# Off-diagonal Q*K of a forgetting attention in bursts of 64-row tile pairs, with the decay moved into V, the exponential's bias and a factor on O

## Chip, cores and metric

The kernel runs on all eight cores of one Trainium2 chip. Core c works on sequence c // 2 of the batch; of its sixteen 512-token chunks the two cores of a pair own every second one, and each core projects keys and values for all of them. The metric is device time in microseconds (us) of the slowest core.

## The reference, cut to what matters

```python
h = rmsnorm(x, g_mix_pre)
a_val, a_gate, q, k, v, f_logit = split(h @ w_in)          # 512, 512, 512, 512, 512, 8 columns
u = causal_depthwise_conv(a_val * sigmoid(a_gate), conv_w, conv_b)     # width 31
conv_out = silu(layernorm(u))
log_f = log_sigmoid(f_logit + b_forget)                    # one per token and head
c = cumsum(log_f)                                          # over the sequence
logits = (q . k) * 64 ** -0.5 + c[t] - c[s]                # 8 heads of 64, masked to s <= t
attn = softmax(logits) @ v
x = x + rmsnorm(concat(conv_out, attn) @ w_out, g_mix_post)
h = rmsnorm(x, g_ffn_pre)
x = x + rmsnorm((silu(h @ w_gate) * (h @ w_up)) @ w_down, g_ffn_post)   # d_ff = 2816
```

x is (4, 8192, 1024) float32. Since softmax divides by its own sum, a factor that is common to all keys of one query drops out, and exp(c[t] - c[s]) can be split into a factor of the query and one of the key.

## The kernel before

Activations are transposed: channels on partitions, 512 tokens (one chunk) in the free dimension, bf16 matmuls, float32 sums. There are 16 chunks (`NCH`); the core owns the odd ones (`NOWN` = 8). Three streams of work share TensorE:

- The projections (`p_stream`, `p_kv`, `p_own`): for each chunk the norm, K (`kp`, eviction `kev`), V (`vp`, `vev`), the forget logits (`fl`, `lg`); for an owned chunk also Q, the gates, the convolution and its layernorm. K, V and Q go to scratch in HBM (`stk`, `stv`, `stq`).
- The attention (`a_stream`): for each owned chunk j and each head, a sweep over the keys.
- The output projection and FFN (`f_stream`), for each owned chunk; the step ("need", j) asks that attention of chunk j be done.

`c_chain` turns forget logits into c once per two chunks: log-sigmoid on ScalarE, a triangular product for the sums inside 128 tokens (`cum`), eight dependent additions on GpSimd (`cca`), and a split of c into three bf16 pieces (`ccb`, `ccc`, `ctr`, `cstv`, `stc`). These pieces are extra rows of K and Q: K has 64 rows, a row of ones and three rows of -c; Q has 64, a row of c and three of ones. So a QK matmul has 68 rows and its result is the full logit.

One attention step (`qk`, `exp`, `pv`) covers 256 keys by 512 queries: two matmuls of 512 columns into two PSUM banks, one ScalarE exponential of 1024 columns per partition into `pt`, and eight value matmuls (128 keys by 128 queries as weights, 65 columns of V and ones) that accumulate into bank 4 (`O`). Banks 0 to 3 hold two steps: QK of step g waits for the exponential of g - 2. The diagonal chunk takes two further steps, whose 128 by 128 corners GpSimd masks (`mask`). After a head, VectorE takes the reciprocal of the 65th column (`rec`) and multiplies (`on`); two heads are turned by TensorE (`tr`). Banks 5 to 7 serve all other groups of matmuls. K arrives in tiles of 1024 keys with 80 rows, V in tiles of 1024 keys; each ring has `NKV` = 5 tiles; `pt` has `NPT` = 4 of 1024 columns.

The order of all instructions is written down ahead of time. The streams are woven by `filler`/`a_step`: for each us of other work a share of attention is emitted such that attention is through when `A_END` = 0.875 of the other work is done. `Plan.order` then runs the list against costs given with each unit: every engine takes the lowest-numbered unit that is ready; on TensorE each stream keeps its own order. A unit of the other work is mostly four 512-column matmuls. Each engine waits on semaphores in that fixed order. SP issues nearly all loads and stores, GpSimd the inputs and the conversion of weights to bf16.

In the profile all matmuls have line L1157 (the helper `mm`), all ScalarE work L1320, two-input VectorE and GpSimd work L1134 and L1135. QK matmuls are `s_qr,s_kr`, value matmuls `s_vr,s_pt`, convolution `s_u,s_w` (four column tiles of 32), FFN `s_h,s_wr`.

Of the kernel before, what the change touches and what calls it, by code (L numbers as in the profile page):

```python
# [48 lines left out]
NPT = 4  # L49
NQ = 4  # L50
NWR = 6

# [3 lines left out]
    "pe": {"scores": "qk", "values": "pv", "turned": "tr", "conv": "cvm", "proj": "kp vp fl qp gg gv hgv op", "ffn": "ugm uu dn",  # L56
           "sums": "nst hst mst xst yst cvs1 cvs2 cum ctr"},
    "act": {"exp": "exp", "squares": "sqx hsq cvsq mq xq yq", "tanh": "ht tg ut cvt", "norm": "nln nex mln mex xln xex yln yex hln hex cmean cvln cvex lgex lgln"},
    "dve": {"begun": "init vhg", "normed": "hs hh h2", "drained": "kev vev qev lg tot cstv mev yev aT", "gated": "ug hu ff1 ff2", "conv": "cacc cm2a cm2b cv1 cv2 cv3 cv4",
            "resid": "res1 res2 fin1 fin2", "attn": "rec on", "sums": "ya ys"},  # L60
    "pool": {"begun": "ones cwh w4", "decay": "cca ccb ccc", "sums": "ma xa ya ms xs ys", "copied": "cvcp", "masked": "mask", "final": "pfin1 pfin2"},
# [3 lines left out]
class Unit:  # L65
    __slots__ = ("eng", "id", "cost", "after", "a", "seq", "stream", "sig", "sem", "step", "batch", "func", "nbytes", "left", "users", "ready", "end", "group", "opens")
# [28 lines left out]
class Plan:  # L95
# [9 lines left out]
    def add(self, eng, id, cost, after=(), stream=None, sig=True, func=None, **a):  # L105
# [6 lines left out]
        u.group = a.get("bank")  # L112
        u.opens = bool(a.get("opens"))
# [12 lines left out]
    def order(self):  # L126
# [25 lines left out]
        todo = len(units)  # L152

# [24 lines left out]
        while todo:  # L178
            best = None
            for e in ENGINES:  # L180
                if e == "pe":
                    heads = [lanes[s][place[s]] for s in lanes if place[s] < len(lanes[s])]
                    b = bank_at()
                    heads = [u for u in heads if u.left == 0 and (b or not u.opens)]
                    at = {u.seq: max(u.ready, b[0] if u.opens else 0.0) for u in heads}
                else:
                    heads = waiting[e]
# [8 lines left out]
            if e == "pe":  # L196
                place[u.stream] += 1
                if u.opens:
# [17 lines left out]
            for v in u.users:  # L216
                v.ready = max(v.ready, u.end if v.eng != e or u.step == 16 or e != "pe" else t + cost)
# [9 lines left out]
def make_plan():  # L227
# [75 lines left out]
    def norm_fin(i, nxt=NCH, every=2):  # L303
# [4 lines left out]
        old = [("fl", i - 3), ("gv", (i - 3) // 2, 3), ("qp", (i - 3) // 2, 3)]  # L308
# [1700 lines left out]
```

## Time and profile before

| | |
|---|---|
| three runs | 2478.65, 2481.27, 2897.58 us, median 2481.27 |
| the profiled execution | 2482.22 us, span of its slowest core (core 4) 2480.7 us |
| TensorE busy | 2342.6 us, 94% of the span |
| ScalarE busy | 1598.4 us, 64% |
| VectorE busy | 977.8 us, 39% |
| GpSimd busy | 531.3 us, 21% |
| DMA | 387.01 MB in 206911 packets |
| first and last exponential of attention | start at 146.4 and 2237.6 us |

A busy time counts an engine from the start to the modelled end of an instruction, so overlapping matmuls count once, and a busy TensorE need not be at its peak; the distance from one start to the next tells its pace. In a row of instructions in order of time, "x4" means four of a kind joined, the first number is the start of the first, the second the time from there to the end of the last, and the bracket the idle time before it with what ended it.

### The profile page before, as it was taken

Reading aid. Unit: us, or ns where it says so; the run is one execution under the profiler, and the core shown is the slowest. Engines: PE = TensorE matmul, PEld = TensorE weight load, DVE = VectorE, ACT = ScalarE, POOL = GpSimd, SP = SyncE. Lnnn points to the kernel's source line nnn. Section 1 sums busy time; section 2 is a strip of 40 time slices with the busy share of each in tenths; the row PEclk is TensorE's granted clock in tenths of the full one; section 3 lists DMA queues with packets and bytes.
Section 4 is the critical chain, followed back from the end, with each engine's and each line's share of the span. In section 5 each row is a group of like instructions: output and inputs, shape, how many; then the busy total and the mean of one; then the engine's idle time right before and its main releaser. Section 6 shows DMA issues by size and latency. Waiting matters only on the chain.

```text
span 2480.7 us, 55816 instructions; the slowest of 8 cores (2454.3 to 2480.7 us)
## 1 busy us (share of the span) xinstructions
PE 2342.6 (94%) x19363; PEld 1210.5 (49%) x19688; DVE 977.8 (39%) x1505; ACT 1598.4 (64%) x1951; POOL 531.3 (21%) x870
## 2 busy tenths in 40 slices
PE   6799989999999999999999999999999999997996
PEld 2354445545554445555555555555555555553442
DVE  3445344453443634423244244233424424332643
ACT  2257667777874867776777677677667767772311
POOL 0321312212122501320130131013013102202301
PEclk9899999999999999999999999999999999998998
DMA  6875856757658667477355535535544643443543
GB/s 148 190 161 137 208 147 149 178 145 186 148 116 201 145 158 211 115 196 224 95 151 164 186 113 174 185 104 146 183 153 134 194 158 109 147 156 108 151 163 104
DMA packets 206911, 387.01 MB, mean 156 GB/s; under 512 B 27776, under 2 KB 109952, under 8 KB 206512
## 3 DMA queue, kind: packets, MB, share of 16 engines
q1 hardware_dynamic: 173408, 299.08, 40.7%
q0 software_dynamic: 33232, 84.34, 16.1%
q8 instruction: 168, 2.75, 0.5%
q14 instruction: 103, 0.84, 0.1%
HBM read 356.22 MB, written 69.11 MB: 171 GB/s over the span
## 4 chain that ended last, share of the span: by engine, by line
PE 84%; issue 5%; DMA 4%; ACT 3%; DVE 2%; POOL 1%; SPq 0%; ACTq 0%; DVEq 0%; POOLq 0%
PE pbig L1157 84%; DMA s_xs<-xT 2%; ACT s_pt L1320 1%; DMA s_kmask<-kmask 1%; DVE s_hT L1135 1%; DVE s_x L1135 1%; ACT s_rstd L1320 1%; POOL s_pt L1704 0%; DMA conv_s<-s_cvst 0%; DVE s_tmp L1134 0%; ACT L1320 0%; DMA attn_s<-s_aT 0%; SPq L1791 0%; POOL s_cc L1134 0%; ACT s_m L1320 0%
## 5 line engine op out<-in xcount | busy, mean ns | idle before, releaser
L1320 ACT ACTIVATE s_pt<-pbig 128x1024 bf16<-128x1024 f32 (+1 forms) x1152 | 1125.1, 986 | 445.0 <-PE pbig L1157 435.3
L1157 PE MATMUL pbig<-s_qr,s_kr 68*128 68x512 bf16 (+2 forms) x2304 | 669.2, 372 | 27.6 <-ACT s_pt L1320 26.5
L1157 PE MATMUL pbig<-s_h,s_wr 128*128 128x512 bf16 x2682 | 674.6, 379 | 12.3 <-DVE s_sa L1135 3.2
L1157 PEld LDWEIGHTS pbig<-s_vr,s_pt 128*128 128x128 bf16 x8832 | 417.4, 98 | 266.7 <-issue 33.0
L1157 PE MATMUL pbig<-s_vr,s_pt 128*128 128x65 bf16 x8832 | 458.3, 194 | 7.0 <-POOL s_pt L1704 4.8
L1157 PEld LDWEIGHTS pbig<-s_h,s_wr 128*128 128x128 bf16 x2816 | 258.2, 97 | 286.8 <-issue 9.1
L1157 PEld LDWEIGHTS pbig<-s_qr,s_kr 68*128 68x128 bf16 x2304 | 188.1, 99 | 176.7 <-issue 49.5
L1135 DVE SCALAR_TENSOR_TENSOR s_sa<-s_th,pbig 128x512 f32<-128x512 f32 x176 | 120.9, 687 | 385.7 <-ACT s_th L1320 384.7
L1134 POOL TENSOR_TENSOR s_ssA<-s_ssA,s_sqr 128x512 f32<-128x512 f32 x112 | 154.6, 1380 | 486.0 <-ACT s_sqr L1320 483.7
L1157 PE MATMUL pbig<-s_actA,s_wr 128*128 128x512 bf16 x975 | 251.0, 378 | 2.2
L1704 POOL TENSOR_SCALAR_AFFINE_SELECT s_pt<-s_pt 128x128 bf16<-128x128 bf16 x256 | 86.5, 365 | 730.8 <-ACT s_pt L1320 730.7
L1320 ACT ACTIVATE s_th<-pbig 128x512 f32<-128x512 f32 (+1 forms) x212 | 125.4, 591 | 113.0 <-PE pbig L1157 107.2
L1157 PE MATMUL pbig<-s_hT,s_winKV 128*128 128x512 bf16 x492 | 134.0, 406 | 16.0 <-DVE s_hT L1135 13.0
L1157 PEld LDWEIGHTS pbig<-s_actA,s_wr 128*128 128x128 bf16 x1024 | 95.0, 97 | 102.9
L1157 PE MATMUL pbig<-s_winKV,s_hT 128*128 128x8 bf16 (+1 forms) x1002 | 137.6, 273 | 1.6 <-issue 0.4
L1135 DVE SCALAR_TENSOR_TENSOR s_actA<-s_sa,pbig 128x512 bf16<-128x512 f32 x128 | 87.8, 686 | 110.9 <-PE pbig L1157 108.8
L1134 POOL TENSOR_TENSOR s_ssV<-s_ssV,s_sqr 128x512 f32<-128x512 f32 x53 | 70.7, 1333 | 276.1 <-ACT s_sqr L1320 275.9
L1134 DVE TENSOR_TENSOR s_tmp<-s_mix,s_rstd 128x512 f32<-128x512 f32 x126 | 104.1, 852 | 56.3 <-ACT s_rstd L1320 56.3
L1157 PE MATMUL pbig<-s_hT,s_winG 128*128 128x512 bf16 x486 | 123.7, 382 | 1.5
L1320 ACT ACTIVATE s_sq<-s_xs 128x512 bf16<-128x512 f32 x128 | 74.2, 623 | 72.0 <-DMA s_xs<-xT 69.9
L1320 ACT ACT_TABLE_LOAD x73 | 93.7, 1283 | 34.9 <-PE pbig L1157 27.8
L1135 DVE SCALAR_TENSOR_TENSOR s_x<-s_tmp,s_vecs,s_x 128x512 f32<-128x512 f32 x120 | 107.9, 921 | 0.3
(119 smaller groups left out, 1837.7 us busy)
## 6 DMA issues: line engine op xcount, KB each, us to landing
s_kr<-k_s SPq DMA_DIRECT2D x288, 160.0 KB, 4.0
s_wr<-wg_b SPq DMA_DIRECT2D x88, 512.0 KB, 3.9
s_wr<-wu_b SPq DMA_DIRECT2D x88, 512.0 KB, 5.0
s_wr<-wd_b SPq DMA_DIRECT2D x128, 352.0 KB, 3.3
s_vr<-v_s SPq DMA_DIRECT2D x288, 130.0 KB, 3.5
s_xs<-xT POOLq DMA_DIRECT2D x48, 512.0 KB, 6.4
s_u<-u_s POOLq DMA_DIRECT2D x32, 540.0 KB, 12.1
s_x<-xT POOLq DMA_DIRECT2D x32, 512.0 KB, 6.8
```

The lines of the kernel that those rows point to most:

```text
L1134: TT = lambda e, out, a, b, op: e.tensor_tensor(out=out, in0=a, in1=b, op=op)
L1135: STT = lambda e, out, a, s, b, op0, op1: e.scalar_tensor_tensor(out=out, in0=a, scalar=s, in1=b, op0=op0, op1=op1)
L1157: ins = eng.matmul(out, lhsT=lhsT, rhs=rhs, start=start, stop=stop, **kw)
L1320: eng.activation(out=out, in_=in_, func=func, **kw).then_inc(sems[u.sem], 1)
L1704: ins = eng.affine_select(out=ap, in_=ap, pattern=[[1, 128]], base=0, channel_multiplier=-1, compare_op=ALU.is_ge, fill=0.0)
```

## The change

Off-diagonal QK is done with 64 rows. K of 1024 keys is stored in two halves, one on partitions 0 to 63 and one on 64 to 127, and Q is stored twice, so two matmuls use the upper and the lower half of TensorE's rows (a pair). One burst is two pairs (`qa`, `qb`, kept together by `glue`), 512 keys by 512 queries, into banks 0 to 3; it waits for the exponential of the burst before. One exponential of 2048 columns per burst (`eb`) reads all four banks, with a bias per head and chunk (`bias`, from `ek`, the running sum at the chunk's end). The part of the decay inside a key's chunk (`wex`) multiplies V and its ones column at eviction (`vev`, `v65`). After the last off-diagonal burst of a head, `sc` multiplies O by a factor per query (`fac`). The diagonal chunk keeps 68 rows (`kq`), the three-piece decay and unscaled V (`vd`), now in four banks with two exponentials and one mask. `c_chain` runs once per chunk, with sums from the chunk's end (`lsa` to `lsc`), and forget logits come ahead of K; V matmuls come after `cum`. Added stores: Q three times (`stq`, six DMAs), own K (`stkd`), own V (`stvd`). `pt` has three tiles of 2048 columns, the Q ring three, `atok` one. The planner also knows a cost for changing TensorE's mode (`SWITCH`), and its `A_END` is 0.80.

```diff
-NPT = 4
-NQ = 4
+NPT = 3
+NQ = 3
+ND = 2
+SWITCH = 0.095
...
+                    if glued is not None:
+                        heads = [u for u in heads if u.stream == glued]
...
+        P.add("act", ("lgex", i), 0.25, [("lg", i), ("lgln", i - 1)])
+        P.add("act", ("lgln", i), 0.26, [("lgex", i), ("lsc", i - 1), ("cum", i - 1)], func="L")
+        P.add("dve", ("lsa", i), 0.22, [("lgln", i), ("cum", i - 1), ("init",)])
+        P.add("dve", ("lsb", i), 0.12, [("lsa", i)])
+        P.add("dve", ("lsc", i), 0.12, [("lsb", i)])
...
+        P.add("pe", ("cum", i), 0.3, [("lsc", i), ("tri",), ("ones",)], stream="cum", bank=b, opens=True, key=(i,))
+        P.add("act", ("wex", i), 0.25, [("cum", i), ("km",)] + [("vev", i - 2, tb) for tb in range(4)] + [("v65", i - 2)], bank=b)
+        P.add("dve", ("ek", i), 0.15, [("cum", i), ("wex", i), ("ek", i - 1), ("al", j - 1)], bank=b)
+        P.add("dve", ("v65", i), 0.15, [("wex", i), ("stv", j - 1)])
...
-            b = yield from group(("vp", i, tb), 8, lambda ks: [("wv",)])
-            P.add("dve", ("vev", i, tb), 0.72, [("vp", i, tb), ("stv", j - 1), ("init",)], bank=b)
+            b = yield from group(("vp", i, tb), 8, lambda ks: [("wv",)], first_after=[("cum", i)])
+            P.add("dve", ("vev", i, tb), 0.78, [("vp", i, tb), ("wex", i), ("stv", j - 1)], bank=b)
...
+            if own:
+                P.add("dve", ("vdv", j, tb), 0.72, [("vp", i, tb), ("stvd", j - 1), ("init",)], bank=b)
...
-            for o in range(2):
-                P.dma("sp", ("stq", j, o), "qst", 262144, [("qev", j, hp) for hp in range(4)], batch=2)
+            for o in range(6):
+                P.dma("sp", ("stq", j, o), "qst", 262144, [("qev", j, hp) for hp in range(4)], batch=6)
...
-        def qk(j, h, tl, n):
+        def qk(j, h, c):
...
+                ca, cb, xa, xb = 2 * 0.108 + SWITCH, 2 * 0.108 + SWITCH, 1.1, 1.1
...
+                ca, cb, xa, xb = 0.39, 0.18, 1.03, 0.58
+            P.add("pe", ("qa", g), ca, src + [("ea", g - 1), ("eb", g - 1)], stream="A", glue=True, c=c, diag=diag, un=un_, hp=hp, g=g)
+            P.add("pe", ("qb", g), cb, [("eb", g - 1)], stream="A", c=c, diag=diag, un=un_, hp=hp, g=g)
...
+            if diag:
+                P.add("act", ("ea", g), xa, [("qa", g), *left.get(g - NPT, []), *first], c=c, j=j, h=h, diag=True, g=g)
+                P.add("act", ("eb", g), xb, [("qb", g)], c=c, j=j, h=h, diag=True, g=g)
+            else:
+                P.add("act", ("eb", g), 2.07, [("qa", g), ("qb", g), *left.get(g - NPT, []), *wait, *first], c=c, j=j, h=h, diag=False, g=g)
...
+                P.add("pe", ("pd", g), cost, [("mask", g), ("vd", hp), ("sc", hp)], stream="A", c=c, diag=diag, hp=hp, g=g)
...
+                P.add("pe", ("pa", g), cost / 2, [("eb", g), *src], stream="A", c=c, un=un_, hp=hp, g=g)
+                P.add("pe", ("pb", g), cost / 2, [("eb", g)], stream="A", c=c, un=un_, hp=hp, g=g)
+                if c == 2 * j:
+                    P.add("dve", ("sc", hp), 0.45, [("pb", g), ("fac", j)], j=j, h=h, g=g)
...
-                    while len(pend) > (3 if pend[0][4] == 0 else 2):
+                    while len(pend) > (2 if pend[0][5] or pend[0][2] == 0 else 1):
...
-    A_END, R_MAX = 0.875, 1.1
+    A_END, R_MAX = 0.80, 1.1
...
-    kring = [tile(f"kr{i}", [80, 1024], BF16) for i in range(NKV)]
+    kring = [tile(f"kr{i}", [128, 512], BF16) for i in range(NKV)]
-    pt = [tile(f"pt{i}", [128, 2, CH], BF16) for i in range(NPT)]
+    pt = [tile(f"pt{i}", [128, 4, CH], BF16) for i in range(NPT)]
...
+                    kt, q = kring[u.un % NKV], qring[u.hp % NQ]
+                    k0 = 256 * (u.c % 2) + 64 * o
+                    for x in range(2):
+                        mm(u, x == 1, pb[o + x][:], kt[64 * x:64 * x + 64, k0:k0 + 128], q[64 * x:64 * x + 64, :], True, True)
...
+                    act(u, p[:], pbig[:, 0:4, :], AF.Exp, bias=tb_[u.j % 2][:, u.c, u.h:u.h + 1])
...
+                TT(eng, O[:, :, 0:65], O[:, :, 0:65], fac[:, u.j, :, u.h].unsqueeze(2).to_broadcast([128, 4, 65]), ALU.mult).then_inc(s, 1)
...
+                eng.affine_select(out=ap, in_=ap, pattern=[[0, 4], [1, 128]], base=0, channel_multiplier=-1, compare_op=ALU.is_ge, fill=0.0).then_inc(s, 1)
```

## Rows read from the trace of the kernel before

**Rows 1.** The page's span, and busy time of each engine with shares and instructions.

```profile
span 2480.7 us, 55816 instructions; the slowest of 8 cores (2454.3 to 2480.7 us)
PE 2342.6 (94%) x19363; PEld 1210.5 (49%) x19688; DVE 977.8 (39%) x1505; ACT 1598.4 (64%) x1951; POOL 531.3 (21%) x870
```

**Rows 2.** The chain that ended last, shares of the span by engine.

```profile
PE 84%; issue 5%; DMA 4%; ACT 3%; DVE 2%; POOL 1%; SPq 0%; ACTq 0%; DVEq 0%; POOLq 0%
```

**Rows 3.** Windows: busy by engine, TensorE's granted clock, DMA share, GB/s.

```profile
146.00:900.00 754.00, 714.80 (x6663) 374.14 (x6755) 335.64 (x559) 540.91 (x676) 187.72 (x436) 0.98 0.69 161
900.00:2100.00 1200.00, 1186.34 (x10084) 628.93 (x10264) 433.45 (x642) 865.19 (x1014) 244.97 (x297) 1.00 0.52 157
2230.00:2260.00 30.00, 13.79 (x112) 7.08 (x113) 4.06 (x7) 7.78 (x10) 3.17 (x8) 0.72 0.45 140
```

**Rows 4.** TensorE's matmuls in order of time in a steady stretch.

```profile
1232.86 1.02 PE L1157 MATMUL pbig<-s_h,s_wr 128*128 128x512 bf16 x4
1233.72 0.60 PE L1157 MATMUL pbig<-s_qr,s_kr 68*128 68x512 bf16 x2
...
1235.02 0.41 PE L1157 MATMUL pbig<-s_vr,s_pt 128*128 128x65 bf16 x8
1235.27 0.60 PE L1157 MATMUL pbig<-s_qr,s_kr 68*128 68x512 bf16 x2
1235.70 1.03 PE L1157 MATMUL pbig<-s_h,s_wr 128*128 128x512 bf16 x4
```

**Rows 5.** Groups of instructions by form: QK of 512 columns.

```profile
L1157 PE MATMUL pbig<-s_qr,s_kr 68*128 68x512 bf16 x2112 | 637.3, 381 | 27.3 <-ACT s_pt L1320 26.5
```

**Rows 6.** TensorE around one unit of the convolution, in order of time.

```profile
294.73 0.59 PE L1157 MATMUL pbig<-s_qr,s_kr 68*128 68x512 bf16 x2
295.26 1.05 PE L1157 MATMUL pbig<-s_u,s_w 128*32 128x512 bf16 x16
296.24 0.23 PE L1157 MATMUL pbig<-s_vr,s_pt 128*128 128x65 bf16 x2
```

**Rows 7.** Groups by form on ScalarE: two sizes of exponential, table loads.

```profile
L1320 ACT ACTIVATE s_pt<-pbig 128x1024 bf16<-128x1024 f32 x1088 | 1102.0, 1022 | 431.7 <-PE pbig L1157 422.7 <-issue 0.9
...
L1320 ACT ACT_TABLE_LOAD x73 | 93.7, 1283 | 34.9 <-PE pbig L1157 27.8 <-DMA s_xs<-xT 5.7
...
L1320 ACT ACTIVATE s_pt<-pbig 128x256 bf16<-128x256 f32 x64 | 24.4, 381 | 13.2 <-PE pbig L1157 12.6
```

**Rows 8.** QK and exponentials in order of time; then all exponentials, first to last.

```profile
1304.47 0.59 PE L1157 MATMUL pbig<-s_qr,s_kr 68*128 68x512 bf16 x2
...
1305.22 1.02 ACT L1320 ACTIVATE s_pt<-pbig 128x1024 bf16<-128x1024 f32 x1 [0.52 <-PE pbig L1157]
...
1543.38 2.93 ACT L1320 ACTIVATE s_pt<-pbig 128x1024 bf16<-128x1024 f32 x3
...
1544.54 0.59 PE L1157 MATMUL pbig<-s_qr,s_kr 68*128 68x512 bf16 x2 [0.45 <-ACT s_pt L1320]
...
L1320 ACT ACTIVATE s_pt<-pbig x1152: 360/1023/1058, 146.4 to 2237.6; 128x1024 bf16<-128x1024 f32 x192
```

**Rows 9.** All engines in order of time after attention's last step.

```profile
2241.15 0.37 SPq L1791 DMA_DIRECT2D attn_s<-s_aT  x1
2249.88 0.37 SPq L1791 DMA_DIRECT2D s_at<-attn_s  x1
...
2254.18 1.44 PE L1157 MATMUL pbig<-s_at,s_wout 128*128 128x512 bf16 x3 [13.91 <-DMA s_at<-attn_s]
```

**Rows 10.** Groups by form: V eviction, scaling of O, mask.

```profile
L1534 DVE CAST s_vst<-pbig 128x512 bf16<-128x512 f32 x64 | 44.2, 691 | 91.2 <-PE pbig L1157 91.1
...
L1134 DVE TENSOR_TENSOR s_atok<-pbig,s_rec 128x256 bf16<-128x256 f32 x64 | 27.0, 422 | 4.7 <-DVE s_rec L1610 0.3
...
L1704 POOL TENSOR_SCALAR_AFFINE_SELECT s_pt<-s_pt 128x128 bf16<-128x128 bf16 x256 | 86.5, 365 | 730.8 <-ACT s_pt L1320 730.7
```

**Rows 11.** DMA issues: count, KB each, median us to landing.

```profile
s_kr<-k_s SPq DMA_DIRECT2D x288, 160.0 KB, 4.0
```

More of the change, by code:

```diff
@@ L216, in order @@
             for v in u.users:
-                v.ready = max(v.ready, u.end if v.eng != e or u.step == 16 or e != "pe" else t + cost)
+                v.ready = max(v.ready, (u.end if v.eng != e or u.step == 16 or e != "pe" else t + cost) - v.lead.get(u.id, 0.0))
                 v.left -= 1
@@ L493, in p_kv @@
         flush("h")
+        b = yield from group(("fl", i), 32, lambda ks: [("wf",)] + [("hs", i, k) for k in range(8)], cost=0.031, step=8)
+        P.add("dve", ("lg", i), 0.19, [("fl", i), ("vecs",), ("lgex", i - 1)], bank=b)
+        b.let_go = (("lg", i),)
+        c_chain(i)
         for hp in range(4):
             b = yield from group(("kp", i, hp), 8, lambda ks: [("wk",)] + [("hs", i, k) for k in ks])
-            P.add("dve", ("kev", i, hp), 0.72, [("kp", i, hp), ("stk", j - 1, 0), ("stk", j - 1, 1)], bank=b)
+            P.add("dve", ("kev", i, hp), 0.72, [("kp", i, hp), ("stk", i - 2, 0), ("stk", i - 2, 1)] + ([("stkd", j - 1, 0), ("stkd", j - 1, 1)] if own else []), bank=b)
             b.let_go = (("kev", i, hp),)
@@ L825, in a_pump @@
                     did = True
+            if dn_[0] < len(heads) and dn_[0] < qf[0] + ND and dn_[0] < qn[0]:
+                n = dn_[0]
+                j, h = heads[n]
+                fk, fv = (head_v[heads[n - ND]], head_v[heads[n - ND]]) if n >= ND else (None, None)
+                P.dma("sp", ("kq", n), ("kq", n % ND), 163840, [("stq", j, 4), ("stq", j, 5), ("stkd", j, 0), ("stkd", j, 1), *[("stc", j, a) for a in range(4)], *[(f"one{n}",) for n in range(4)]]
+                      + ([("qb", fk)] if n >= ND else []), h=h, j=j, free=fk)
+                P.dma("sp", ("vd", n), ("vd", n % ND), 66560, [("stvd", j)] + ([("pd", fv)] if n >= ND else []), h=h, j=j, free=fv)
+                dn_[0] += 1
+                did = True
@@ L850, in qk @@
-            msk = [(blk, bi, c0) for blk, bi, c0, _ in tl if blk >= d]
-            if msk:
-                P.add("pool", ("mask", g), 0.35 * len(msk), [("exp", g)], tiles=msk, g=g)
-            last_step[(j, h, tl[-1][0] // 8)] = g
-            last_step[(j, h)] = g
-            pend.append((j, h, tl, g, n, bool(msk)))
-            return cost
+            diag = c == 2 * j + 1
+            hp = hpos[(j, h)]
+            if not diag:
+                un_ = upos[(j, h, c // 2)]
+                src = [("kr", un_), ("qr", hp)]
+                ca, cb, xa, xb = 2 * 0.108 + SWITCH, 2 * 0.108 + SWITCH, 1.1, 1.1
+            else:
+                un_ = None
+                src = [("kq", hp)]
+                ca, cb, xa, xb = 0.39, 0.18, 1.03, 0.58
@@ L908, in a_stream @@
             a_pump()
+            P.add("dve", ("bias", j), 0.2, [("ek", 2 * j)] + ([("eb", head_v[(j - 2, NH - 1)])] if j > 1 else []), free=head_v[(j - 2, NH - 1)] if j > 1 else None)
             t0 = fa[0]
```

576 lines of the change are left out of this document (328 added, 248 removed).

## The prediction

> **What bounds the kernel now.** I read the page's totals first, then the chain that ended last, then windows over the stages, and last single instructions in order of time. The totals show TensorE busy for 94% of the span and ScalarE for 64% [rows 1]; the chain lies on TensorE for 84% and on ScalarE for 3% [rows 2]. "Busy" is not yet "at its peak", so the pitch from start to start decides. In a steady stretch four 512-column matmuls take 0.86 us (1232.86 to 1233.72), two QK matmuls 0.43 us (1235.27 to 1235.70), eight matmuls of the values 0.25 us (1235.02 to 1235.27), one behind the other [rows 4]. From 900 to 2100 us the engine is 98.9% busy at a granted clock of 1.00, its full 2.4 GHz [rows 3]. So the attention does not run beside TensorE's other work: each of its columns is paid for. QK waited for ScalarE for only 26.5 us in all [rows 5]. One hole is due to order: attention's last exponential starts at 2237.6 [rows 8], its output is stored at 2241.15, reloaded at 2249.88, and TensorE starts again at 2254.18, having waited 13.9 us [rows 9]; the granted clock of 2230 to 2260 is 0.72 [rows 3].
>
> **The parts, in us of the profiled execution** (2482.2, of which 1.5 lie outside its span of 2480.7; the median of the runs is 2481.3, so no correction is needed).
>
> *QK.* The off-diagonal part is 8 heads times 64 chunks of 512 keys, 512 bursts of four 512-column matmuls, 2048 of the 2112 such matmuls [rows 5]. Now four cost twice 0.43, 0.86. After, four are two pairs; if the two of a pair run side by side they cost 2 x 0.216 = 0.43. The trace has no 64-row pair, but it has the column tiles of the convolution: 16 of them, in four sets of four, occupy 0.98 us (295.26 to 296.24) [rows 6], where side by side would be 4 x 0.216 = 0.86 and one after the other 3.5. So tiles do overlap. The same rows price the change of mode: two QK matmuls before the tiles take 0.53 instead of 0.43, and the tiles end 0.12 later than their columns need, 0.01 of it the tiles' own offsets. I take 0.10 in and 0.10 out, one excursion per burst, since the two halves are issued back to back. New cost 0.43 + 0.20 = 0.63, gain 0.23, times 512: **-118**. All of it lies on the path, since the engine has no idle time to lose [rows 3]. Bounds: changes of mode that hide in waits (512 x 0.43 = 220 gained), and no overlap at all (0.86 + 0.20 against 0.86, 102 lost). I take the side-by-side value, as column tiles are the nearest row. The Trainium skill, "TensorE: Matmul & The Clock Gate", Measured speedup vs the span model, has four row tiles at 3.07 times, not 4, so a set costs 1.3 matmuls; if that held for a pair, 1024 x 0.3 x 0.216 = 66 of the gain would go and the sum be 2435. No row here shows a 64-row pair.
>
> *The diagonal.* Same columns as before, same full-height matmuls, ten value matmuls: 0.
>
> *Exponentials.* 1024 columns take 1.022 us and 256 take 0.381 [rows 7], 0.835 ns a column, so 2048 should take 1.022 + 1024 x 0.835/1000 = 1.88 (at most twice 1.022 = 2.04). ScalarE gains 512 x (2.04 - 1.88) = 82 and pays 64 x 0.2 = 13 for a second diagonal piece of 512 columns instead of 256. The decay chain now runs per chunk, 16 times instead of 8: up to 16 more table loads of 1.28 [rows 7], 20. ScalarE's total falls by some 45. It isn't the bound, so: 0. What is new is the alternation. Before, QK of step g waited for the exponential of g-2; now all four banks belong to one burst, and QK, exponential, QK follow strictly. The bare loop from rows 8: 0.53 from the last QK start to the exponential (the second of the two that begin at 1304.47, 0.22 later, to 1305.22), 1.88 for it, 0.14 back to the next QK (1543.38 + 1.02 to 1544.54), 0.22 for the first pair: 2.77. TensorE may be inside a unit of 0.86 of other work when the banks come free, on average 0.43: 3.2. What is queued on ScalarE ahead of the exponential adds more. The work of TensorE per burst is the cover: attention runs from 146.4 to 2237.6 [rows 8], 2091 for 512 bursts and 64 diagonals, now 4.1 per burst and its share of a diagonal. After, the stretch loses 118, and the planner's end of attention goes from 0.875 to 0.80 of the other work, so the stretch may be some 1850 to 1900 long. With 64 diagonals at 2.9 (bare 0.53 + 0.22 + 1.02 + 0.60 + 0.14, plus 0.4) = 186, each burst has (1875 - 186)/512 = 3.3. That is just over 3.2: I expect it to hold with small stalls, and put them at **+15** (about half of the 26.5 that QK waits now, on top of it; between 0 and the rival below).
>
> *The hole at 2240.* With attention ahead of the other work the reload is early: **-12** of the 13.9. If attention slips, it stays: 0.
>
> *VectorE.* Added: 32 unscaled copies of V at 0.69, 64 scalings of O by the factor at 0.42 (both from rows 10), some 80 small operations under 0.42. That is 22 + 27 + at most 34 on an engine 39% busy [rows 1]. Each scaling stands before the diagonal's value matmuls; the mask covers it (four selects of 0.365 now, one instruction after, between 0.37 and 1.46 [rows 10]), and without that cover it would cost 0.42 + 0.3 for 64 heads, 46. I take 0. GpSimd loses the 128 additions of the decay chain: 0.
>
> *Projections.* Forget logits move ahead of K, and V waits for the cumulative sum and the weight built from it. The wait: two table loads of 1.28 and about six operations of 0.2 to 0.42, at most 5.1. The cover: four K groups of eight matmuls, 6.9. Queued behind it on TensorE are the V groups, and for VectorE's V eviction the banks. 0; without cover 16 x 5 = 80. Sixteen more fp32 products for the sums: **+2**.
>
> *Queues.* Stores grow: Q is written three times, K and V of own chunks twice, K per chunk. That is 72 more stores at about 0.6 and 128 more loads (diagonal K/Q and V) at about 0.35 on SP, 90 of issue time spread over 2480. Bytes: 288 loads of K at 160 KB [rows 11] become 224 of 128 and 64 of 64 KB, which pays for the added loads; stores add 17 MB to 387. The DMA engines are 69% busy before 900 and 52% after [rows 3], plus 4%: 0, at most a few us in the projections.
>
> Sum: 2482.2 - 118 + 15 - 12 + 2 = **2369**.
>
> **Rivals.**
> 1. *The loop sets the end.* Attention then ends at 146 + 512 C + 186, and what must follow is 2480.7 - 2237.6 = 243. So the time is 575 + 512 C, with C the loop. The forecast is C = 3.5, which also marks the deciding point: below it other work fills, above it each 0.1 costs 51. With 3.7 it is 2469. With one whole unit of 0.86 and half a waiting operation of 0.6 in it, 2.77 + 0.86 + 0.3 = 3.93, it is **2587**, slower. For: three units of 0.86 don't fit into the 2.4 that QK must leave, two leave a hole. Against: exponentials are shorter than now by column, and 3.2 is the mean case. The Trainium skill, "TensorEngine Tiling (Array Packing)", Performance Considerations, says that tiling speeds up TensorE but not PSUM evacuation, which is this rival in general form. No row here shows it for QK.
> 2. *The pairs do not run side by side.* Rows are shared out differently from columns, and no row shows it. With each second matmul 0.216 behind the first: 2369 + 1024 x 0.216 = **2590**. With a third of that, 0.072: 2369 + 74 = **2443**. [...] Against: the convolution's sets of four. By the Trainium skill's 3.07, same page and section, it would be the 2435 named above.
> 3. *The projections lose their cover* (V behind the sums, more stores, the busiest stretch of DMA): 2369 + 80 = **2449**, no change by measurement. For: that stretch already holds most of TensorE's waits, 39 us of idle from 146 to 900 against 14 from 900 to 2100 [rows 3].
>
> **Chances.** The forecast and its spread (2315 to 2430): 0.62. Loop at 3.6 to 3.8 (2430 to 2520): 0.10; loop beyond 3.82 (over 2531): 0.08. Pairs partly 0.05, not at all 0.05. Projections 0.10. A measurement of this kernel can tell about 2%, that is below 2432 or above 2531. Faster: 0.62 and a little of the partial cases, 0.63. Slower: 0.08 + 0.05 and a little, 0.14. The same: 0.23. Range: from 2312 (no added stalls, half of the mode changes hidden in the waits for the exponential) to 2505, which leaves out the slower cases and a few on the low side.
>
> **What would show it.** Right: starts of the two matmuls of a pair within some 10 ns and the pair 0.22 from the next; an excess of about 0.10 on either side of each burst; exponentials of 1.88; no hole between attention's store and its reload; TensorE above 97% from 900 to 2000. Wrong: idle of TensorE ended by the exponential above 50 us in total (rival 1), a second matmul of a pair 216 ns after the first (rival 2), idle before V's matmuls ended by ScalarE or VectorE in the first 900 us (rival 3).

## The result and the profile after

The changed kernel takes **2621.55 us** (median of 2619.05, 2621.55 and 2927.97) where the kernel before takes 2481.27: 1.057 times as long, 95% interval 1.0539 to 1.0601. It is slower by 5.7%, where the prediction had 2369 and a range up to 2505. Slow executions, in which the cores of one or both dies showed a lower clock (like the 2927.97), are left out of every ratio here and of the times of e4 and e8; the other medians include them.

The totals, the chain and the three groups around attention, from the profile of the changed kernel (its slowest core; line numbers have moved, matmuls are L1197 and ScalarE L1370):

```profile
span 2620.0 us, 54594 instructions; the slowest of 8 cores (2587.9 to 2620.0 us)
PE 2315.2 (88%) x19712; PEld 1085.0 (41%) x19712; DVE 1037.8 (40%) x1713; ACT 1610.4 (61%) x1485; POOL 458.6 (18%) x549
...
PE 69%; ACT 9%; DMA 9%; issue 6%; DVE 3%; SPq 2%; POOL 1%; ACTq 0%; DVEq 0%; POOLq 0%
...
L1370 ACT ACTIVATE s_pt<-pbig,s_tb 128x2048 bf16<-128x2048 f32 x512 | 1006.2, 1965 | 439.6 <-PE pbig L1197 438.8
...
L1197 PE MATMUL pbig<-s_qr,s_kr 64*128 64x512 bf16 x2048 | 331.1, 402 | 136.5 <-ACT s_pt L1370 135.3
...
L1813 POOL TENSOR_SCALAR_AFFINE_SELECT s_pt<-s_pt 128x512 bf16<-128x512 bf16 x64 | 44.0, 688 | 943.7 <-ACT s_pt L1370 943.7
...
L1370 ACT ACT_TABLE_LOAD x79 | 101.4, 1283 | 47.5 <-PE pbig L1197 37.8
L1370 ACT ACTIVATE s_pt<-pbig 128x1024 bf16<-128x1024 f32 (+1 forms) x128 | 96.7, 807 | 50.7 <-PE pbig L1197 50.5
```

TensorE is busy for 88% of a longer span, against 94% [rows 1], and the chain's share on ScalarE is 9% where it was 3% [rows 2]. TensorE's longest waits, in all, with count and the longest:

```profile
PE pbig L1197 <- ACT s_pt L1370: 156.0, 119, 3.5
PE pbig L1197 <- DVE s_hT L1175: 26.0, 32, 3.4
PE pbig L1197 <- DMA s_wr<-wd_b: 16.0, 6, 6.3
```

QK waits for the exponential for 156 us instead of 26.5 [rows 5]. The windows (busy time of each engine, then the granted clock, the DMA share and GB/s) answer to [rows 3]:

```profile
core 7: us, PE busy (x) PEld busy (x) DVE busy (x) ACT busy (x) POOL busy (x), PEclk, DMA share, GB/s
146.00:900.00 754.00, 674.81 (x6622) 331.86 (x6621) 344.81 (x667) 537.60 (x531) 118.99 (x212) 0.94 0.79 174
900.00:2100.00 1200.00, 1081.66 (x9730) 500.55 (x9728) 416.37 (x622) 830.93 (x666) 221.17 (x215) 0.94 0.49 144
2282.00:2620.00 338.00, 303.31 (x1400) 135.48 (x1398) 168.32 (x230) 80.91 (x123) 76.10 (x63) 0.96 0.45 148
```

From 900 to 2100 TensorE was 98.9% busy at a clock of 1.00. Now it is 90.1% busy (1081.66 of 1200), at 0.94. Both losses can be seen in 18 us of the changed kernel. TensorE in order of time (and one exponential), start, duration, and in the bracket the idle time before with its releaser:

```profile
1604.11 2.75 PE L1197 MATMUL pbig<-s_actA,s_wr 128*128 128x512 bf16 x12
1606.70 0.81 PE L1197 MATMUL pbig<-s_actB,s_wr 128*128 128x512 bf16 x3
1607.44 0.61 PE L1197 MATMUL pbig<-s_qr,s_kr 64*128 64x512 bf16 x4
1607.98 0.67 PE L1197 MATMUL pbig<-s_vr,s_pt 128*128 128x65 bf16 x16
1608.48 0.81 PE L1197 MATMUL pbig<-s_actB,s_wr 128*128 128x512 bf16 x3
1608.49 1.97 ACT L1370 ACTIVATE s_pt<-pbig,s_tb 128x2048 bf16<-128x2048 f32 x1 [1.65 <-PE pbig L1197]
1610.71 0.61 PE L1197 MATMUL pbig<-s_qr,s_kr 64*128 64x512 bf16 x4 [1.42 <-ACT s_pt L1370]
1611.25 0.66 PE L1197 MATMUL pbig<-s_vr,s_pt 128*128 128x65 bf16 x16
1612.50 3.45 PE L1197 MATMUL pbig<-s_actA,s_wr 128*128 128x512 bf16 x8 [0.59 <-DMA s_wr<-wd_b]
1615.88 0.68 PE L1197 MATMUL pbig<-s_qr,s_kr 64*128 64x512 bf16 x4
1616.49 0.66 PE L1197 MATMUL pbig<-s_vr,s_pt 128*128 128x65 bf16 x16
1616.99 1.89 PE L1197 MATMUL pbig<-s_actA,s_wr 128*128 128x512 bf16 x8
```

and two windows of it:

```profile
1604.10:1612.50 8.40, 6.40 (x65) 2.91 (x61) 8.40 (x10) 6.75 (x7) 3.22 (x3) 1.00 0.36 108
1612.70:1616.10 3.40, 3.40 (x10) 1.05 (x10) 3.40 (x3) 1.88 (x3) 3.40 (x3) 0.50 0.15 41
```

*What is to be seen.* (1) The cover between bursts, that is the other work TensorE has there, is uneven: 15 matmuls of other work before the burst at 1607.44, three before the one at 1610.71. Three take 0.65, the exponential takes 1.97, so QK waits 1.42. (2) After that idle time, and a second hole of 0.59 that ends with a load of weights (`s_wr<-wd_b`), the granted clock falls to 0.50, which is 1.2 GHz: the eight matmuls from 1612.50 take 3.38 to the next start, 0.42 each, where the twelve from 1604.11 took 2.59, 0.216 each. (3) The burst itself is as forecast: 1607.44 to 1607.98 is 0.54 for four matmuls, and the three 512-column matmuls before it take 0.74 instead of 0.65.

**A balance of the span.** To compare kernels I split each span. *Work*: matmuls counted by kind, each at its start-to-start pitch at 2.4 GHz, a pair at one pitch. *Mode changes*: switches between full and tiled matmuls, at 0.095 each (0.096 in and 0.092 out are measured below). *Half clock*: half of TensorE's busy time in stretches at 1.2 GHz. *Ends*: before the first and after the last matmul. *Waits*: the rest. It holds a little more than idle time: TensorE's idle time between its first and last matmul is 112 before and 280 after, and the other 26 and 49 are what the prices do not catch. In us:

| kernel | span | work | mode changes (count) | half clock | ends | waits | first to last exp | rest after it |
|---|---|---|---|---|---|---|---|---|
| before | 2480.7 | 2278.7 | 12 (128) | 25 | 27 | 138 | 146–2238 | 243 |
| after | 2620.0 | 2061.4 | 97 (1018) | 107 | 26 | 329 | 173–2282 | 339 |
| difference | +139 | -217 | +85 | +82 | -1 | +191 | | |

The saving is there, 217 - 85 = **132** net. Waits of 191 (168 of them idle time in the trace) and a lower clock worth 82 bury it. By stretches of the kernel (TensorE idle ahead of QK / ahead of other work / time at 1.2 GHz): start to the first exponential 0/31/27 before, 0/51/34 after; to the last eviction of Q (792, 836) 21/11/17, then 38/22/72; the rest of attention 6/17/14, then **125/28/184**; behind attention 0/26/38, then 0/16/24.

### The profile page after: what moved, and what is told of

Same layout as the page of the kernel before. It is cut to its first block, busy times and chain, and to the rows that moved or that the text cites. A ratio compares the mean times of both kernels' runs of the same rounds, so it can differ in the third digit from the quotient of the medians.

```text
span 2620.0 us, 54594 instructions; the slowest of 8 cores (2587.9 to 2620.0 us)
## 1 busy us (share of the span) xinstructions
PE 2315.2 (88%) x19712; PEld 1085.0 (41%) x19712; DVE 1037.8 (40%) x1713; ACT 1610.4 (61%) x1485; POOL 458.6 (18%) x549
## 4 chain that ended last, share of the span: by engine, by line
PE 69%; ACT 9%; DMA 9%; issue 6%; DVE 3%; SPq 2%; POOL 1%; ACTq 0%; DVEq 0%; POOLq 0%
PE pbig L1197 69%; ACT s_pt L1370 7%; SPq L1900 2%; DMA s_xs<-xT 2%; DMA s_wr<-wg_b 1%; DMA s_m<-m 1%; ACT L1370 1%; DMA s_wr<-wd_b 1%; DVE s_x L1175 1%; ACT s_rstd L1370 1%; DMA conv_s<-s_cvst 1%; DMA v_s<-s_vst 1%; DMA s_vr<-v_s 1%; DMA wd_b<-w_down 1%; DMA u_s<-s_ust 1%
## 5 line engine op out<-in xcount | busy, mean ns | idle before, releaser
L1370 ACT ACTIVATE s_pt<-pbig,s_tb 128x2048 bf16<-128x2048 f32 x512 | 1006.2, 1965 | 439.6 <-PE pbig L1197 438.8
L1197 PE MATMUL pbig<-s_h,s_wr 128*128 128x512 bf16 x2816 | 652.8, 382 | 15.1 <-DVE s_sa L1175 7.1
L1197 PE MATMUL pbig<-s_qr,s_kr 64*128 64x512 bf16 x2048 | 331.1, 402 | 136.5 <-ACT s_pt L1370 135.3
L1197 PEld LDWEIGHTS pbig<-s_h,s_wr 128*128 128x128 bf16 x2816 | 262.3, 98 | 314.6 <-issue 34.9
L1197 PEld LDWEIGHTS pbig<-s_vr,s_pt 128*128 128x128 bf16 x8192 | 297.1, 101 | 185.5 <-issue 183.8
L1197 PE MATMUL pbig<-s_vr,s_pt 128*128 128x65 bf16 x8192 | 351.7, 200 | 1.8 <-DMA s_vr<-v_s 1.8
L1197 PE MATMUL pbig<-s_actA,s_wr 128*128 128x512 bf16 x1024 | 248.1, 389 | 16.0 <-DMA s_wr<-wd_b 16.0
L1370 ACT ACTIVATE s_th<-pbig 128x512 f32<-128x512 f32 (+1 forms) x212 | 125.2, 591 | 171.1 <-PE pbig L1197 169.0
L1813 POOL TENSOR_SCALAR_AFFINE_SELECT s_pt<-s_pt 128x512 bf16<-128x512 bf16 x64 | 44.0, 688 | 943.7 <-ACT s_pt L1370 943.7
L1197 PEld LDWEIGHTS pbig<-s_qr,s_kr 64*128 64x128 bf16 x2048 | 62.9, 95 | 340.5 <-issue 340.0
L1197 PEld LDWEIGHTS pbig<-s_actA,s_wr 128*128 128x128 bf16 x1024 | 97.5, 100 | 128.4 <-issue 28.4
L1197 PE MATMUL pbig<-s_winKV,s_hT 128*128 128x512 bf16 x512 | 131.6, 410 | 6.8 <-DVE s_ust L1175 4.4
L1197 PE MATMUL pbig<-s_hT,s_winKV 128*128 128x512 bf16 x512 | 129.4, 401 | 7.2 <-DVE s_ek L1174 5.8
L1370 ACT ACTIVATE s_pt<-pbig 128x1024 bf16<-128x1024 f32 (+1 forms) x128 | 96.7, 807 | 50.7 <-PE pbig L1197 50.5
L1197 PE MATMUL pbig<-s_hT,s_winG 128*128 128x512 bf16 x512 | 122.5, 385 | 2.1 <-DVE s_ust L1175 2.0
L1661 DVE COPY s_mix<-pbig 128x512 f32<-128x512 f32 x64 | 44.3, 692 | 187.1 <-PE pbig L1197 186.9
```

Of the source, the lines that this page charges most:

```text
L1197: ins = eng.matmul(out, lhsT=lhsT, rhs=rhs, start=start, stop=stop, **kw)
L1370: eng.activation(out=out, in_=in_, func=func, **kw).then_inc(sems[u.sem], 1)
L1661: eng.tensor_copy(out=mix[:, ob, :], in_=fb(u.group)[:]).then_inc(s, 1)
L1813: eng.affine_select(out=ap, in_=ap, pattern=[[0, 4], [1, 128]], base=0, channel_multiplier=-1, compare_op=ALU.is_ge, fill=0.0).then_inc(s, 1)
```

## Experiments

All ratios are against the kernel before, with 95% intervals; each kernel is derived from the changed one unless said otherwise. The loop theory: burst, exponential, burst cannot be covered evenly by the list as written, and what TensorE idles there also costs clock. Its rival, the mode theory: the changes of mode, or the pairs, cost more than priced. Three further suspects came up on the way: the size of units, the planner's horizon (how far ahead other work may be placed), and `A_END`.

**e1, banks in two halves.** The burst is undone into two pairs, each with an exponential of its own; the value matmuls wait for their half only. The planner is told the new costs, with one more rule for when it may open a group of other work, so the list is a new one too.

```diff
-  ca, cb, xa, xb = 2 * 0.108 + SWITCH, 2 * 0.108 + SWITCH, 1.1, 1.1
+  ca, cb, xa, xb = 2 * 0.108 + 2 * SWITCH, 2 * 0.108 + 2 * SWITCH, 1.03, 1.03
-  P.add("pe", ("qa", g), ca, src + [("ea", g - 1), ("eb", g - 1)], stream="A", glue=True, ...
-  P.add("act", ("eb", g), 2.07, [("qa", g), ("qb", g), ...
+  P.add("pe", ("qa", g), ca, src + [("ea", g - 1)], stream="A", ...
+  P.add("act", ("ea", g), xa, [("qa", g), ...
+  P.add("act", ("eb", g), xb, [("qb", g)], ...
-  heads = [u for u in heads if u.left == 0 and (b or not u.opens)]
+  heads = [u for u in heads if ... and not (u.opens and u.seq > limit + AHEAD - 60)]
```

> Keeps the 64-row pairs and everything around them, and gives back the handshake on two banks: qa and qb are no longer held together, qa waits only for the exponential of banks 0 and 1, qb for that of banks 2 and 3, and each half burst has its own exponential of 1024 columns. The change of TensorE's mode is now paid twice per burst. The loop theory (QK, one exponential over all four banks, QK; idle time of TensorE, and a granted clock that falls after it): QK's idle time ended by exponentials falls from 156 us to 20 to 50, time at half clock from 316 us to 90 to 150, 512 more excursions cost 512 x 0.2 = 102; so 2621 - 120 - 90 + 102 = about 2510 (2470 to 2550). The mode theory (the changes of mode and half-height tiles are what lowers the clock and starves the engine): twice the changes, half clock stays at 300 us or more, time 2700 or more.

Measured: 2538.2 us, ratio 1.022 (1.0149 to 1.0291), 83 us under the changed kernel, with 1214 mode changes instead of 1018. QK waits 65.9 us:

```profile
PE pbig L1198 <- ACT s_pt L1370: 65.9, 108, 2.6
```

By the mode theory this kernel should have been the slowest. The theory falls as an explanation of the result. The strict alternation is a cause, though the new list has a share in the gain that this run does not separate.

**e2, full rows.** The bursts stay, but each matmul has 128 rows, so nothing runs side by side and no mode changes. The logits are no longer those of the reference.

```diff
-  mm(u, x == 1, pb[o + x][:], kt[64 * x:64 * x + 64, k0:k0 + 128], q[64 * x:64 * x + 64, :], True, True)
+  mm(u, x == 1, pb[o + x][:], kt[0:128, k0:k0 + 128], q[0:128, :], True, True)
```

> Keeps the loop and the order of every instruction, and takes the tile pairs away: the four QK matmuls of a burst use all 128 rows, one after the other, with no change of mode (each score is then the sum over two blocks of keys, so the attention's values are not the reference's). Loop theory: QK costs 0.86 instead of 0.63 per burst, and the loop grows by the same 0.2, so 118 more: 2720 to 2760, QK's idle time about 156, half clock 250 to 330 us. Mode theory: without tiles the clock comes back to 0.98, which gives back 85 of the 118: 2620 to 2660.

Measured: 2734.48 us, 1.1012 (1.0948 to 1.1075), 113 more than with pairs. The balance: work +221, mode changes -92, waits +17, half clock -35, sum 111. So the pairs earn what their columns say less their mode changes, also in this slow kernel, and the rest of the change without them loses 253 (2734.48 less 2481.27). One part of the expectation failed: it has *more* waits than the changed kernel and still less time at half clock, 213 us against 315, below the 250 to 330 of the expectation. At like idle time, pairs go with a lower clock.

```profile
1500.00:1800.00 300.00, 270.04 (x2311) 141.16 (x2310) 97.08 (x152) 195.83 (x153) 41.17 (x37) 0.98 0.45 136
```

That is e2; the same window of the changed kernel, just as busy, at 0.93:

```profile
1500.00:1800.00 300.00, 269.41 (x2428) 124.85 (x2425) 89.69 (x137) 205.26 (x157) 44.71 (x43) 0.93 0.45 141
```

**e3, a short exponential in the same list.** ScalarE does the first 1024 of a burst's 2048 columns only, and the value matmuls read these twice, so half of the probabilities are wrong. Every instruction stays in its place.

```diff
-  act(u, p[:], pbig[:, 0:4, :], AF.Exp, bias=...)
+  act(u, p[:, 0:2, :], pbig[:, 0:2, :], AF.Exp, bias=...)
```

> Keeps the bursts, their pairs and the order of every instruction; the exponential covers only banks 0 and 1 (1024 of the 2048 columns), and the values use these twice (half of the scores are left out). The loop shrinks from 2.87 to 1.93. Loop theory: QK's idle time and most of the half clock go: 2621 - 150 - 85 = about 2385 (2350 to 2430), QK's idle under 20, half clock under 150 us. Mode theory: ScalarE is no bound, so the time stays above 2550 and half clock above 250 us.

Measured: 2548.79 us, 1.0268 (1.0212 to 1.0324). The loop theory missed here, as I had put it. With 0.85 us less in the loop, 512 times, only 73 us came back, and QK still waits 84:

```profile
PE pbig L1197 <- ACT s_pt L1370: 84.0, 84, 3.1
```

The order on TensorE is fixed, and it was written for an exponential of 2.07. Where the list has little between two bursts, QK waits even for a short one. The mode theory's marks for this run (above 2550, over 250 us at half clock) were all but met, with 2548.79 and 254, so by itself it does not tell the two theories apart. e1 and e5 do.

**e5, the same short exponential, and the list written for it.** As e3 (the same half of the computation left out), and:

```diff
-  P.add("act", ("eb", g), 2.07, [...
+  P.add("act", ("eb", g), 1.05, [...
```

> As e3_shortexp (the exponential covers 1024 of 2048 columns, half of the scores are left out), but the planner is told 1.05 us for it instead of 2.07, so the order of the instructions is made for the short loop. In e3 QK still waited 84 us for exponentials that were done in half the time, in places where the list has no other work between two bursts. List theory (the order was written for a loop of 3.1 us, and its holes stay whatever the exponential takes; with a short loop planned they are gone): QK's idle time under 30 us, half clock under 130 us, 2350 to 2430. Rival (something other than the loop holds the bursts apart, such as the decay chain, loads of K and V, or ScalarE's other work): not under 2500.

Measured: **2403.61 us**, 0.9685 (0.9671 to 0.97). The order alone is worth 145 us more than e3. The exponential, the waits and a window of this kernel:

```profile
L1370 ACT ACTIVATE s_pt<-pbig,s_tb 128x1024 bf16<-128x1024 f32 x512 | 569.7, 1113 | 499.9 <-PE pbig L1197 499.0
```

```profile
PE pbig L1197 <- ACT s_pt L1370: 31.1, 26, 6.1
```

```profile
1200.00:1500.00 300.00, 297.52 (x2798) 138.22 (x2797) 118.11 (x172) 164.91 (x193) 65.11 (x58) 1.00 0.50 149
```

TensorE is 99% busy at the full clock, attention runs from 176 to 2050, 1874 us long, and the kernel has as many mode changes as the changed one (99 us of them). So pairs and mode changes, with all their cost, do not hold the kernel above 2400 or lower the clock, if the bursts are covered. This is shown with an exponential of 1.11 us a burst, not with the whole one of 1.97.

**e4, finer units.** The groups of other matmuls come in units of two instead of four.

```diff
-  def group(id, nk, after, cost=MM, step=4, first_after=(), stream="F", **a):
+  def group(id, nk, after, cost=MM, step=2, first_after=(), stream="F", **a):
```

> The planner's units of other work are two matmuls instead of four (0.43 us instead of 0.86); all instructions are the same, their order is not. If the loop loses time because whole units don't fit between two bursts, QK's idle time falls to 60 to 110 us and half clock to 150 to 250 us: 2500 to 2560. If unit size doesn't matter: 2610 to 2630. Mode theory: as now.

Measured: 2553.64 and 2567.36 us, ratio 1.0311 (1.0237 to 1.0386). The wait for the exponential falls from 156 to 102.8.

**e10, the horizon.** Loads and other work may be planned further ahead of the oldest open unit of TensorE.

```diff
-  AHEAD, AHEAD_DMA = 280, 25
+  AHEAD, AHEAD_DMA = 600, 200
```

> The changed kernel with its horizons alone changed: AHEAD, AHEAD_DMA = 600, 200 in place of 280, 25, so that loads and other work may be put further ahead of the oldest open TensorE unit. Nothing else differs. Theory (other work comes late because its loads are held close behind a lagging attention): a good part of the 143 us that e7 gained comes back by this alone, 2540 to 2580. Rival (the burst needs finer units, and the horizon is without effect): 2605 to 2625.

Measured: 2587.69 us, 1.0452 (1.0424 to 1.048), between the two expectations: a real effect of some 34 us, and less than I thought. Wait for the exponential 128.3.

**e8, where attention ends.** `A_END` is put back to its old value.

```diff
-  A_END, R_MAX = 0.80, 1.1
+  A_END, R_MAX = 0.875, 1.1
```

> Only A_END goes back from 0.80 to 0.875, so attention is spread over more of the other work. If attention was packed more tightly than its loop allows, the waits of QK fall by a third and the tail after attention shortens by some 50: 2560 to 2590. If the packing doesn't matter, 2610 to 2630.

Measured: 2580.16 and 2598.12 us, ratio 1.0431 (1.0397 to 1.0466). Attention ends at 2355 instead of 2282 and leaves 242 behind it instead of 339; wait for the exponential 107.7. So 0.80 did end attention earlier, by 73 us, but it kept 97 us more of other work for the end that was wanted as cover. Here TensorE also waits 9.4 us again for attention's output to be reloaded (`s_at<-attn_s`), which the changed kernel does not.

**e6, no bias.** The exponential reads no bias per partition, so the decay between chunks is missing from the result.

```diff
-  act(u, p[:], pbig[:, 0:4, :], AF.Exp, bias=tb_[u.j % 2][:, u.c, u.h:u.h + 1])
+  act(u, p[:], pbig[:, 0:4, :], AF.Exp)
```

> The exponential of 2048 columns without its bias operand (the decay between chunks is left out), all else the same. If the operand costs the 0.09 us by which 1.965 exceeds 1.88, the instruction takes 1.88; if the fourfold bank width does, it stays at 1.965. The time moves by less than 50 us in either case.

Measured, a single run: 2618.88 us.

```profile
L1370 ACT ACTIVATE s_pt<-pbig 128x2048 bf16<-128x2048 f32 x512 | 960.2, 1875 | 454.7 <-PE pbig L1197 453.6
```

The exponential takes 1.875, the forecast's 1.88; what is more in the 1.965 of the changed kernel is the bias operand's 0.09. By itself it is worth about nothing in this list, as far as one run tells.

**e7, the list made again for the bursts.** Units of two, the exponential costed at 1.97, `A_END` 0.85, the horizon of e10. All of the change's computation is kept.

```diff
-  AHEAD, AHEAD_DMA = 280, 25
+  AHEAD, AHEAD_DMA = 600, 200
...
-  def group(..., step=4, ...
+  def group(..., step=2, ...
...
-  for s in (0, 4):             # U matrices of the FFN
+  for s in (0, 2, 4, 6):
...
-  P.add("act", ("eb", g), 2.07, ...
+  P.add("act", ("eb", g), 1.97, ...
...
-  A_END, R_MAX = 0.80, 1.1
+  A_END, R_MAX = 0.85, 1.1
```

> The changed kernel with its planner set for the loop: other work in units of two matmuls (also in the FFN's up projection), the exponential's cost 1.97 as measured, A_END 0.85, and loads and other engines' units allowed further ahead of TensorE (AHEAD 600, AHEAD_DMA 200 instead of 280 and 25). List theory: QK's idle time under 60 us, half clock 120 to 180 us, 2430 to 2480, at or a little under the kernel before. Rival (the loop's loss does not depend on the list): 2550 or more. A version that beats both would need less than 2460.

Measured: 2478.74 us, 0.9982 (0.9967 to 0.9997): 143 us under the changed kernel, level with the kernel before.

```profile
span 2473.3 us, 54739 instructions; the slowest of 8 cores (2446.6 to 2473.3 us)
PE 2279.3 (92%) x19776; PEld 1061.3 (43%) x19776; DVE 1044.7 (42%) x1713; ACT 1595.8 (65%) x1477; POOL 457.1 (18%) x549
...
L1197 PE MATMUL pbig<-s_qr,s_kr 64*128 64x512 bf16 x2048 | 315.4, 386 | 48.0 <-ACT s_pt L1370 45.4
```

**e9, e1 with e7's numbers.** The two halves of the banks, with the horizon and `A_END` of e7 and exponentials costed 1.11. All units of other work stay at four matmuls; the U matrices too, where the expectation had them at two. To the edits of e1 come:

```diff
-  AHEAD, AHEAD_DMA = 280, 25
+  AHEAD, AHEAD_DMA = 600, 200
...
-  A_END, R_MAX = 0.80, 1.1
+  A_END, R_MAX = 0.85, 1.1
...
-  ca, cb, xa, xb = ..., 1.03, 1.03
+  ca, cb, xa, xb = ..., 1.11, 1.11
```

> The two-bank alternation of e1 together with the longer horizons of e7: halves of a burst each have their own pair of banks and their own exponential of 1024 columns (costed 1.11), AHEAD, AHEAD_DMA = 600, 200, A_END 0.85, U matrices in units of two matmuls, the other groups left at four; K, Q, V and the results are as in the changed kernel. Theory (order of the list and horizons starve TensorE, the clock falls after the idle): e1 still had 66 us of waits for the exponential and a tail of 241; e7 took 28 off after, mostly by idle of other work. So the waits should be 170 to 200 and the half-clock loss 30 to 50 at 1200 to 1250 mode changes (115 to 120 us): 2061 + 118 + 40 + 28 + 185 = 2432, range 2410 to 2480, the first version at or below the kernel before. Rival (one burst alternation costs nothing extra once the list is re-made): no better than e7, 2470 to 2500, since 20 us more of mode changes take what the waits give.

Measured: 2494.48 us, 1.0046 (1.0028 to 1.0064). The expectation of 2432 missed, the rival's 2470 to 2500 holds: 1270 mode changes cost 121, and the waits stay at 239. Against e7, which keeps the whole bursts, the two halves are 16 us slower (units of other work differ as well).

```profile
L1370 ACT ACTIVATE s_pt<-pbig,s_tb 128x1024 bf16<-128x1024 f32 x1024 | 1088.8, 1118 | 281.9 <-PE pbig L1198 276.2
L1198 PE MATMUL pbig<-s_qr,s_kr 64*128 64x512 bf16 x2048 | 350.1, 388 | 63.0 <-ACT s_pt L1370 59.2
```

**e11, the kernel before with such planner numbers.** Nothing of the change is in it.

```diff
-  AHEAD, AHEAD_DMA = 280, 25
+  AHEAD, AHEAD_DMA = 600, 60
...
-  A_END, R_MAX = 0.875, 1.1
+  A_END, R_MAX = 0.85, 1.1
```

> The kernel before with the planner's numbers alone moved in the same direction: AHEAD, AHEAD_DMA = 600, 60 and A_END 0.85. If e7's gain came from mending what the bursts broke, the kernel before gains little here, 2465 to 2485 (its waits of 138 us lie mostly in start, projections and tail). If the old numbers were poor for either kernel, it gains 30 or more: under 2450.

Measured: 2479.02 us, 0.9991 (0.9975 to 1.0007). The old numbers were no handicap to the kernel before, so, as far as these numbers go, what e7 gained is damage mended that the bursts had done to the list. (Units of two in the kernel before were not tried, nor the whole horizon of e7 for loads.)

The balance of all of them, in us:

| kernel | span | work | mode changes | half clock | waits | of which QK for exp | first to last exp | rest after |
|---|---|---|---|---|---|---|---|---|
| after | 2620.0 | 2061 | 97 | 107 | 329 | 156 | 173–2282 | 339 |
| e1 two halves | 2539.8 | 2061 | 115 | 67 | 270 | 66 | 175–2298 | 241 |
| e2 full rows | 2731.2 | 2282 | 4 | 73 | 345 | 174 | 175–2393 | 338 |
| e3 short exp | 2558.9 | 2061 | 97 | 82 | 290 | 84 | 176–2219 | 340 |
| e5 short, list too | 2400.6 | 2061 | 99 | 35 | 177 | 31 | 176–2050 | 350 |
| e4 units of two | 2565.4 | 2075 | 99 | 80 | 284 | 103 | 173–2217 | 349 |
| e10 horizon | 2584.8 | 2061 | 98 | 82 | 313 | 128 | 171–2286 | 299 |
| e8 `A_END` | 2596.6 | 2061 | 98 | 101 | 308 | 108 | 173–2355 | 242 |
| e7 list again | 2473.3 | 2075 | 100 | 54 | 216 | 46 | 167–2222 | 251 |
| e9 halves, list | 2493.9 | 2061 | 121 | 46 | 239 | 64 | 172–2256 | 237 |
| e11 before, numbers | 2472.8 | 2279 | 12 | 30 | 124 | 19 | 145–2230 | 243 |

The waits and the half-clock loss fall and rise nearly together, but for e2. Against the kernel before, units, horizon and `A_END` alone take 2.6, 1.2 and 1.4 points off the ratio's 5.7; all at once, with the exponential's cost, 5.9.

## Why the prediction was wrong

- *QK, "-118"*: **right**. Away from half clock, the second matmul of a pair starts 3 ns after the first (median of 927), pairs follow at 222 ns (463), a burst starts 312 ns after a 512-column matmul in place of 216 and ends 308 ns before what follows: 0.096 in, 0.092 out, against 0.10 and 0.10. The balance has 132 net. So rival 2 is out. The Trainium skill's 3.07 of four row tiles ("TensorE: Matmul & The Clock Gate", Measured speedup vs the span model) does not show in a pair here, where a pair takes 222 ns and one matmul 216 (mode changes apart), and the 2435 had no part in the result.
- *The loop, "+15" on a cover of 3.3*: **the step that failed**. Its parts were good: 0.53 from the last QK to the exponential (median, as forecast), 0.23 for the burst's starts, 0.145 from the exponential's end to the next QK where QK had waited for it (forecast 0.14). The exponential took 1.965, not 1.88 (the bias, e6). So the bare loop is 2.87 for the 2.77 of the prediction. Over all bursts QK came 0.77 after the exponential's end (median), which sums to 3.50, the point that the prediction called deciding; but most of that is TensorE still at its other work, and no wait. The error was that the prediction compared a *mean* loop with a *mean* cover and took a margin of 0.1 for enough. The list as written doesn't deliver the mean: it had 15 matmuls before one burst and three before the next. The trace has 448 turns from one burst to the next with no diagonal between. Their other work is 2.03 us in the mean (0.216 for each 512-column matmul, others by their columns), but 154 of them have less than 1.8, and these hold 122.0 of the 122.5 us that QK waits in the 448. In e7 there are 89 such turns, with 41 us. In all QK waited 119 times, 156 us, three times the 50 that the prediction had named as its sign of being wrong. e5 shows the other side: with a loop 0.85 shorter *and* the list written for it, attention took 1874 us, as the forecast's 1850 to 1900, and the kernel 2403.61. e3, with the short loop alone, did not get there.
- *A term that was missing: the clock*. The prediction let idle time cost its own length. Here 315 us ran at 1.2 GHz, 96 before, and that took 82 more. It had even read 0.72 beside the old hole [rows 3], and did not carry it to the holes it put into attention. Its "+15" would have been more than 15 for that alone.
- *The hole at 2240, "-12"*: it went (matmuls of `s_h,s_wr` and `s_at,s_wout` follow each other without a gap between 2281 and 2300). That attention stands early in the other work has a part in it, as the wait is back with 9.4 in e8, but it is not enough: e1 (10.6) and e4 (5.0) have the wait at 0.80 too. In time attention ended later than before, 2282 to 2238, and left 339 us behind it, 96 more. The step "the end of attention goes from 0.875 to 0.80" was read as a shorter attention. It took cover away, as e8 shows by putting it back: 1.4 points of the ratio, some 34 us.
- *Rival 1* had the mechanism in the main, at 0.18: the loop, not TensorE's own work, sets the pace. But it priced one loop that is too long at every turn, where QK waited at 119. Its formula with the measured ends and its own 186 for the diagonals: 173 + 186 + 512 C + 339 = 2620 gives C = 3.75. At that C it had said 575 + 512 x 3.75 = 2495. The 125 between them are the 27 of the start and the 96 of the end, which it held fixed. The Trainium skill's rule that tiling speeds up TensorE but not PSUM evacuation ("TensorEngine Tiling (Array Packing)", Performance Considerations) agrees with the trace so far, as the exponential took 1.965 a burst however short QK was. But the shorter QK is not what brought the waits: e2, with full rows in the same bursts, waits 174 us for the exponential.
- *Projections and start, "0"*: **low**. The first exponential starts 27 us later, and the stretch from there to the last eviction of Q is 17 longer, with 11 more idle ahead of other work and 55 more at half clock. The last matmul of the gates ends at 937 instead of 858. The waits named by rival 3 exist (`s_ls` 7.0 in all, `s_ek` 6.3, the eviction of V for the diagonal 4.4), nowhere near its 80. What makes the start late was not tried.
- *Queues, "0, at most a few us"*: **low**. TensorE waited 26.3 us for loads (16.0 of it for the weights `wd_b`, 5.0 for `kq`), where before it waited 13.9, all in the hole. The DMA engines were 79% busy from 146 to 900 where the prediction had 69 and 4 more, and the chain lies on DMA for 9% instead of 4%. The wider horizon of e10 did not take this wait away. No run shows what the added stores alone cost.
- *ScalarE, "-45"*: its total rose by 12, to 1610.4: the bias alone is 512 times 0.09, 46; table loads rose by 6, not 16. *Diagonal, "0"*: its QK waited 20.7 us for exponentials, part of the 156, and the 5.0 for `kq`. *VectorE, GpSimd*: no long wait of TensorE for the added operations; the mask takes 0.69, inside the bounds given.

What stays open: what the 216 us of waits in e7 would take to close, as the 2403.61 of e5 needs half the exponentials. No kernel with the whole computation came out clearly faster than the kernel before. Nor is it settled why pairs go with more time at half clock at like idle, while e5, with the same pairs, runs attention at 1.00: pairs and their mode changes came together in every run.

## What to carry to other kernels

- Where an engine works through a list written ahead, price a new dependent loop by the smallest cover between two of its turns, not by the mean. Look at what the change hands over all at once: QK used to run two steps ahead of its exponential, and with all four banks in one burst it cannot, whether its matmuls are short or long (156 us of waits with pairs, 174 with full rows).
- Give an idle gap on TensorE a second price, the half-clock time after it. Here 168 us of added idle time came with 82 more, and 180 us with 47 in e2.
- A change that alters the rhythm needs the list made again (unit size, horizon, where attention ends). It was worth 143 us here, more than the arithmetic gain of 132. Splitting the banks in two helped while the list was poor for the bursts (e1, 83 us less) and no more once it was made again (e9 is 16 us above e7).

## What was unexpected of the hardware

- A bias per partition costs ScalarE 0.09 us an instruction: 1.965 against 1.875 at 2048 columns, 1.113 against 1.021 at 1024 (by form, the diagonal's exponentials without bias).
- Row tiles of 64 run side by side to within 3 ns, and each change of mode costs 0.09 to 0.10, in and out, also at this rate of 1018 in a kernel.
- Short holes, 1.42 and 0.59 us in the stretch shown, can be followed by 3.4 us at 1.2 GHz; one of 0.70, ahead of the burst at 1625.95, was not; with full rows (e2) a kernel with 12 us more of idle time spent 102 us less at that clock.
